# Sorting a mixture-of-experts stage by load: six steps over one ring of 18 weight matrices in place of eight steps over parity slots

### What does this kernel compute?

```python
def hierarchical_moe(h, w_rg, b_rg, w_re, b_re, w1, w3, w2):
    ...
    _, g_sel = lax.top_k(g_logits, 1)
    ...
    top_l, top_i = lax.top_k(e_in, TOPK_IN_GROUP)
    wts = jax.nn.softmax(top_l, axis=-1) * jnp.take_along_axis(p_group, g_sel, axis=1)
    eid = g_sel * EXPERTS_PER_GROUP + top_i
    y = grouped_expert_ffn(xt, eid.reshape(-1), wts.reshape(-1), w1, w3, w2)
```

### What was edited?

All 96 expert matrices now go through one ring of 18 slots, in one list of loads (`LOADS`) of 12 groups, two to a step. Steps 0 to 3 have four experts of 64 slots as before, steps 4 and 5 have eight experts of 32 slots (`tiles`), so six steps hold 32 experts. The first two steps take experts 0 to 7 as they are numbered. The other 24 are sorted by load on DVE (`expert_order`); SP reads the number of each from a list in SBUF before its loads. An expert beyond its 64 or 32 slots would be finished in overflow units of up to 128 slots after step 5. By the counts above, position 16 of the sorted list has 12 tokens and no place is exceeded, so there are none.

Gate and up of an expert lie in one pair of ring slots, and `hidden` multiplies with both in one matmul of 512 columns. A step does all products of its first group (with `down`), then all of the second; before it did the gate and up products of both pairs first. It waits for all gate and up matrices of a group before the first product. The gather uses three banks. From step 2 on the 0/1 matrix comes from each token's place in the sorted order (`destinations`, `place`), with ten DVE instructions where it was four. `destinations` is worked out in step 0 and `overflow_list` between steps 0 and 1, both on DVE. One load, number 16 (`LATE`), has its slot where these keep their numbers; ACT issues it once `overflow_list` is done. The slots that were six separate ones are in the ring as well. The steps are written out, without loops.

In the mixer part the branch weights have a ring of three buffers of their own (`BRAW`, `load_branch`), loaded one unit later than their unit, and the split no longer waits for them. The first six expert loads are issued one per unit from unit 12 on, three more at units 24, 25 and 26, and eight at the end of the part.

```diff
+STEP_SLOTS = 256
+STATIC = 8
+WIDE = 16
+CAP_WIDE, CAP_NARROW = 64, 32
+STEPS = 6
+GROUPS = 2 * STEPS
+RING = 18
...
-        kb_at = NRAW * RAWW
+        RAW = [area(i * RAWW, 8 * 260) for i in range(NRAW)]
+        BRAW = [area(NRAW * RAWW + i * BRW, BRW) for i in range(NRAW)]
+        kb_at = NRAW * (RAWW + BRW)
...
+        RING_PAIRS = [both(EX[:, 0:2 * SLOT]), both(EX[:, 2 * SLOT:4 * SLOT]), both(EX[:, 4 * SLOT:6 * SLOT]),
+                      both(last(2, 2)), both(EX[:, 6 * SLOT:8 * SLOT]), both(EX[:, 8 * SLOT:10 * SLOT]),
+                      both(EX[:, 10 * SLOT:12 * SLOT]), tails, both(last(0, 2))]
+        LATE = 2 * 8
...
+        def tiles(n, pair):
+
+            if n < 4:
+                return [(4 * n + 2 * pair + e, CAP_WIDE * e, CAP_WIDE) for e in range(2)]
+            return [(WIDE + 8 * (n - 4) + 4 * pair + e, CAP_NARROW * e, CAP_NARROW) for e in range(4)]
+
+        LOADS = []
+        for g in range(GROUPS):
+            at = [position for position, _, _ in tiles(g // 2, g % 2)]
+            for position in at:
+                LOADS += [(position, 0, g), (position, 1, g)]
+            LOADS += [(position, 2, g) for position in at]
+        LOAD_OF = {(position, kind): i for i, (position, kind, _) in enumerate(LOADS)}
...
                 if n >= NRAW:
-                    m = n - NRAW
-                    sp.wait_ge(s.w_lo, 2 * m + 2)
-                    if NIN <= m < NIN + NGATE:
-                        sp.wait_ge(s.branch_ps, m - NIN + 1)
-                for dst, src in unit_dmas(n):
-                    sp.dma_start(dst, src).then_inc(raw_in[n % NRAW], 16)
...
+                    sp.wait_ge(s.w_lo, 2 * (n - NRAW) + 2)
+                dst, src = unit_dma(n)
+                sp.dma_start(dst, src).then_inc(raw_in[n % NRAW], 16)
...
+            def load_branch(g):
+
+                if g >= NRAW:
+                    sp.wait_ge(s.branch_ps, g - NRAW + 1)
+                dst, src = branch_dma(g)
+                sp.dma_start(dst, src).then_inc(branch_in[g % NRAW], 16)
...
+                if 0 <= n - 1 - NIN < NGATE:
+                    load_branch(n - 1 - NIN)
...
+                if PREFETCH_AT <= n < PREFETCH_AT + 6:
+                    load_expert(n - PREFETCH_AT, LOADS[n - PREFETCH_AT][0])
                 if n == APART_AT:
...
-                if n == PREFETCH_AT:
-                    for slot in range(DOUBLE):
-                        load_expert(1, slot, 1)
+                if APART_AT <= n < APART_AT + 3:
+                    i = (6, 7, LATE + 1)[n - APART_AT]
+                    load_expert(i, LOADS[i][0])
...
             sp.wait_ge(s.w_lo, 2 * UNITS)
-            for slot in range(6, 9):
-                load_expert(0, slot, 0)
+            for i in (8, 9, 10):
+                load_expert(i, LOADS[i][0])
             sp.wait_ge(s.tile_done, TT)
-            for slot in (0, 1, 9, 10, 11):
-                load_expert(0, slot, 0)
-            sp.wait_ge(s.wsel_ready, TT)
-            load_expert(0, DOUBLE - 1, 0)
...
+            for i in (11, 12, 13, 14, 15):
+                load_expert(i, LOADS[i][0])
...
+            def freed(i):
+
+                _, kind, g = LOADS[i - RING]
                 if kind < 2:
-                    sp.wait_ge((s.gates_ps, s.hid_ps)[kind], n * 2 + 1 + pair)
+                    sp.wait_ge(s.hid_ps, g + 1)
                 else:
-                    sp.wait_ge(s.y_ps, n * 4 + 2 + 2 * pair)
...
+                    sp.wait_ge(s.y_ps, 2 * g + 2)
+
+            for i in range(RING, LOAD_OF[STATIC, 0]):
+                freed(i)
+                load_expert(i, LOADS[i][0])
+            sp.wait_ge(s.order_ready, 1)
+            expert = {}
+            for i in range(LOAD_OF[STATIC, 0], len(LOADS)):
+                position, kind, _ = LOADS[i]
+                if kind == 0:
+                    expert[position] = sp.value_load(LIST[0:1, position:position + 1], min_val=0, max_val=NE - 1)
+                freed(i)
+                load_expert(i, expert[position])
...
             step(0)
-            with act.Fori(1, NQ) as i:
-                step(i)
             act.wait_ge(s.over_ready, 1)
-            count = act.value_load(LIST[0:1, 0:1], min_val=0, max_val=MAXOVER)
+            position, kind, _ = LOADS[LATE]
+            act.dma_start(ring_slot(LATE), (e_gate, e_up, e_down)[kind][position]).then_inc(exp_in[LATE], 16)
+            for n in range(1, STEPS):
+                step(n)
...
+            def expert_order():
+
+                olink(V.scalar_tensor_tensor(KEY, index, -1.0 / 64, CNT, ALU.mult, ALU.add))
+                olink(V.tensor_scalar(KEY[:, 0:STATIC], below(STATIC), -1000.0, -92000.0, ALU.mult, ALU.add))
+                olink(V.tensor_tensor(PAIRWISE, across(KEY), down_to(KEY), ALU.is_gt))
+                olink(V.reduce_sum(POS, PAIRWISE, AXX))
+
+                olink(V.tensor_tensor(PAIRWISE, across(POS), down_to(index), ALU.is_equal))
+                olink(V.tensor_tensor(PAIRWISE, PAIRWISE, across(index), ALU.mult))
+                olink(V.reduce_sum(LF[:, 0:NE], PAIRWISE, AXX))
+                V.tensor_copy(LIST[0:1, 0:NE], LF[0:1, 0:NE]).then_inc(s.order_ready, 1)
...
+            def place(n, part, place):
+
+                after(dve, s.wselt_ps, n * 2)
+                after(dve, s.gather_ps, n * 4)
+                slot = tab("iota")[:, 0:STEP_SLOTS]
+                for t in range(TT):
+                    V.tensor_scalar(SEL[:, t, :], slot, place(0, t), None, ALU.is_equal).then_inc(s.sel_part, 1)
+                    V.tensor_scalar(WSEL[:, t, :], slot, place(0, t), WGT[:, 0, t:t + 1], ALU.is_equal, ALU.mult)\
...
+                    V.scalar_tensor_tensor(SEL[:, t, :], slot, place(1, t), f32(SEL[:, t, :]), ALU.is_equal, ALU.add)\
+                        .then_inc(s.sel_chain, 1)
+                    after(dve, s.wsel_part, part * 4 + 2 * t + 2)
+                    V.tensor_tensor(WSEL[:, t, :], WSEL[:, t, :], WSEL2, ALU.add).then_inc(s.wsel_ready, 1)
...
+            def hidden(n, pair):
+
+                after(pe, s.hid_ready, n * 2 - 1 + pair)
+                for position, _, _ in tiles(n, pair):
+                    arrived(position, 0)
...
                         pe.wait_ge(s.xe_ready, n * 8 + k + 2)
-                    for e in range(2):
-                        w = expert_slot(parity, slot_plan.index((pair, kind, e)))[:, k * FF:(k + 1) * FF]
...
+                        x = xe[:, k, pair * P + at:pair * P + at + width]
+                        ins = mm(bank[pair][at:at + width, :], x, wide(LOAD_OF[position, 0] % RING // 2, k),
                                  start=(k == 0), stop=(k == KD - 1), skip_group_check=True)
-                ins.then_inc((s.gates_ps, s.hid_ps)[kind], 1)
...
+            def step(n):
+
+                more = n + 1 < STEPS
+                hidden(n, 0)
+                if n:
                     scatter(n - 1)
+                hidden_t(n, 0)
                 select_t(n, 0)
-                hidden(n, parity, 0, 1)
+                down(n, 0, 0)
                 select_t(n, 1)
-                hidden(n, parity, 1, 0)
-                hidden_t(n, 0)
-                hidden(n, parity, 1, 1)
-                if gather_next:
-                    gather_part(n + 1, 0)
-                down(n, parity, 0, 0)
+                down(n, 0, 1)
+                hidden(n, 1)
+                if more:
+                    gather_part(n + 1, 0, outputs=n * 4 + 2)
+                    gather_part(n + 1, 1, outputs=n * 4 + 2)
                 hidden_t(n, 1)
-                if gather_next:
-                    gather_part(n + 1, 1)
-                down(n, parity, 0, 1)
-                if gather_next:
-                    gather_part(n + 1, 2)
-                down(n, parity, 1, 0)
-                if gather_next:
-                    gather_part(n + 1, 3)
-                down(n, parity, 1, 1)
```

More of the change, by code:

```diff
@@ L710, in step @@
                         .then_inc(s.hid_t, 1)
-                for pair in range(2):
                     for half in range(2):
@@ L1229, in _, with select_last_static @@
[L1229 to L1231 removed]
+            dve.drain().then_inc(s.o_free, 2)
+            expert_order()
+            def select_last_static():
+                select_quad(1)
+                destinations()
+            step(0, select_last_static, add_previous=False)
+            overflow_list()
+            for n in range(1, STEPS):
+                step(n, (lambda: select_sorted(n + 1)) if n + 1 < STEPS else None)
```

450 lines of the change are left out of this document (257 added, 193 removed).

### What did one profiled run look like?

How to read it: one execution, slowest core, us unless ns; L and a number is a source line. 1 busy time by engine, 2 the same in 40 slices (tenths; PEclk the granted TensorE clock), 3 DMA queues, 4 the chain that set the end, 5 groups by cost and what they waited for, 6 DMA issues and landing times.

```text
span 529.4 us, 8835 instructions
## 1 busy us (share of the span) xinstructions
PE 502.3 (95%) x3475; PEld 378.5 (71%) x3475; DVE 298.5 (56%) x594; ACT 160.9 (30%) x286; POOL 5.8 (1%) x15
## 2 busy tenths in 40 slices
PE   3999999999998999999499999999999999999993
PEld 3999987979998999987476565655656566565641
DVE  3579657867785665663784455444445444445424
ACT  6482654444443454453501101011020101102013
POOL 3100000000000000000000000000000000000000
PEclk9999999999999999999779999999999999999997
DMA  9875449736345596556939999949999999988502
GB/s 300 218 229 160 126 166 378 285 101 195 106 133 166 154 377 201 164 171 249 385 113 399 423 407 405 397 162 354 423 363 425 393 391 423 363 350 315 201 0 83
DMA packets 53586, 141.02 MB, mean 266 GB/s; under 512 B 8395, under 2 KB 39474, under 8 KB 41266
## 3 DMA queue, kind: packets, MB, share of 16 engines
q1 hardware_dynamic: 53266, 140.50, 71.2%
q10 hardware_dynamic: 288, 0.07, 0.1%
HBM read 139.51 MB, written 1.05 MB: 265 GB/s over the span
## 4 chain that ended last, share of the span: by engine, by line
PE 90%; DVE 3%; DMA 3%; ACT 1%; issue 1%; SPq 0%; DVEq 0%; ACTq 0%
PE bank L1577 22%; PE bank L1603 11%; PE bank L1272 8%; PE bank L1273 8%; PE bank L1274 8%; PE bank L1477 5%; PE bank L1539 4%; PE bank L1616 3%; PE bank L1540 3%; PE bank L1258 3%; PE bank L1617 3%; PE bank L1331 2%; DMA expert_slots<-in_w_in 1%; DMA expert_slots<-in_w_branch 1%; PE bank L1495 1%; PE bank L1493 1%
## 5 line engine op out<-in xcount | busy, mean ns | idle before, releaser
L1272 PE MATMUL bank<-act_hi,w_high 128*128 128x256 f32 x384 | 111.9, 291 | 1.5 <-DVE act_lo L768 1.0
L1274 PE MATMUL bank<-act_lo,w_high 128*128 128x256 f32 x384 | 107.9, 281 | 0.0
L1273 PE MATMUL bank<-act_hi,w_low 128*128 128x256 f32 x384 | 107.9, 281 | 0.0
L761 DVE TENSOR_TENSOR w_low<-expert_slots,w_high 128x1024 fp32r<-128x1024 f32 (+4 forms) x63 | 71.9, 1170 | 23.6 <-ACT w_high L551 23.3
L1272 PEld LDWEIGHTS bank<-act_hi,w_high 128*128 128x128 f32 x384 | 72.8, 190 | 3.9 <-DVE w_low L761 2.0
L1577 PE MATMUL bank<-expert_slots,merged_t 128*64 128x256 f32 x640 | 73.3, 382 | 0.0
L551 ACT ACTIVATE w_high<-expert_slots 128x1024 fp32r<-128x1024 f32 (+4 forms) x63 | 61.9, 1020 | 36.5 <-DMA expert_slots<-in_w_branch 11.2
L1273 PEld LDWEIGHTS bank<-act_hi,w_low 128*128 128x128 f32 x384 | 72.4, 189 | 0.6 <-issue 0.2
L1274 PEld LDWEIGHTS bank<-act_lo,w_high 128*128 128x128 f32 x384 | 72.4, 189 | 0.0
L1577 PEld LDWEIGHTS bank<-expert_slots,merged_t 128*64 128x64 f32 x640 | 44.6, 137 | 24.8 <-issue 3.1
L1603 PE MATMUL bank<-expert_slots,scratch 128*64 128x512 f32 x256 | 61.6, 604 | 0.0
(11 more groups left out here) (229 smaller groups left out, 662.4 us busy)
## 6 DMA issues: line engine op xcount, KB each, us to landing
expert_slots<-in_w_exp_down SPq DMA_DIRECT2D x32, 1024.0 KB, 6.9
expert_slots<-in_w_exp_up SPq DMA_DIRECT2D x24, 1024.0 KB, 7.5
expert_slots<-in_w_gate SPq DMA_DIRECT2D x16, 1024.0 KB, 5.7
expert_slots<-in_w_exp_gate SPq DMA_DIRECT2D x16, 1024.0 KB, 13.8
expert_slots<-in_w_in SPq DMA_DIRECT2D x8, 1024.0 KB, 6.9
scratch<-in_w_exp_up SPq DMA_DIRECT2D x8, 1024.0 KB, 9.4
scratch<-in_w_exp_gate SPq DMA_DIRECT2D x8, 1024.0 KB, 12.6
apart<-in_w_exp_gate SPq DMA_DIRECT2D x8, 1024.0 KB, 8.4
```

The costliest lines, as they stand in the source:

```text
L761: ins = V.tensor_tensor(part_slice(WL, q, where), raw, f32(part_slice(WH, q, where)), ALU.subtract)
L1272: mm(dst, wh, xh, start=first, stop=False)
L1273: mm(dst, wl, xh, start=False, stop=False)
L1274: return mm(dst, wh, xl, start=False, stop=last)
```

### How long did it take before?

| | |
|---|---|
| Time, median of 3 runs (lowest to highest) | 530.96 us (530.78 to 530.97) |
| Profiled execution: its own time, span | 531.39 us, 529.4 us |
| PE busy in the span | 502.3 us, 95% |
| DVE, ACT busy | 298.5 us, 160.9 us |
| Read from HBM | 139.51 MB |
| First product of the expert stage starts | 271.6 us into the span |

### Did it help?

The kernel now needs 4.1% less time.

The changed kernel takes **510.63 us** (median of five executions) against 530.96 us before. The ratio is 0.959, with a 95% interval of 0.955 to 0.962: faster by about 4%. That execution took 512.82 us with a span of 510.9, while the four executions that it is one of have a median of 510.37 (507.8 to 512.8). It is thus 2.4 us above its median, which is to be kept in mind where the sum is checked.

What follows compares the result with a forecast made beforehand. PE bounds each wide step, transfers close behind and the bound in steps 4 and 5. The end at 505.4, less 1.4 for the mixer, plus 2.0 around the span gave 506.0 us; forecast 505.7, rounded 506, range 493 to 522.

Steps and rivals of the forecast that it cites:

- The likeliest case: Whole kernel: four column groups at once, transfers as the bound in steps 4 and 5; 498 to 514 us, chance 0.66.
- step 0: First expert step: without a scatter but with hand-overs before the transposes, it takes 29.5 us.
- from `down` to the end of the span: After the last group's `down` starts: 16.9 us to the end, taken from the kernel before.
- The mixer part: Before the expert steps: the split no longer waits for a branch transfer; 1.4 us off, between nothing and 1.9.
- The stall in step 1: Before step 1's first `down`: PE waits 4.6 us for LATE, plus 1.4 for the clock; 6.0 us, bounds nothing to 15.
- The wide steps: Steps with experts of 64 slots: 32.0 us each after step 0, the stall in step 1 apart.
- the queue at 410 us: From step 4 on: loads 60 to 65 under way until about 411.5, then 30 loads of 2.47 us without gap, to 485.6.
- The rule on HBM: Expert loads: a limit of about 358 GB/s would make a matrix take 2.93 us and the time near 520.
- The rival of two column groups: Steps 4 and 5: narrow hidden products take 14.4 us, total 523.5 us; chance 0.12, including anything between two and four.
- The 8.8 us for a narrow group's hidden products: Steps 4 and 5: the skill's narrow-matmul figures give 8.8 us in place of 7.2, the sum about 3 us higher.
- The cold clock at the end: Last group: PE, idle some 10 us, starts at 1.2 GHz; hidden products take 10.2 us instead of 7.2.

Runs made afterwards that it cites:

- without the list: Changed kernel with the 25 DVE instructions that make the overflow list replaced by two, a count of zero written instead: 501.8 us, ratio 0.944.
- the turned ring: Changed kernel with the overflow list made in two parts and LATE's slot first used by load 32 instead of load 16: 502.1 us, ratio 0.946.
- with 36: Changed kernel with 36 matmuls on unused data ahead of the last group's wait for its matrices: 510.5 us, ratio 0.959.
- with 54 matmuls: Changed kernel with 54 matmuls on unused data ahead of the last group's wait for its matrices: 510.2 us, ratio 0.954.
- the turned ring with 36 unused matmuls: The turned ring plus 36 matmuls on unused data ahead of the last group's wait for its gate and up matrices: 498.5 us, ratio 0.941.

### Why was the prediction right, and where its sum was off?

The forecast was 506 us and the time is 510.6, inside 493 to 522, faster as forecast. The likeliest case is the one that happened: four column groups at once, a stall in step 1, and transfers as the bound from step 4 on. Its steps, with the predicted times less the 1.4 us for the mixer part:

| step | predicted | measured |
| --- | --- | --- |
| first hidden products start | 270.2 | 269.9 |
| step 0 | 29.5 us | 28.9 us |
| stall in step 1, clock included | 6.0 us | 9.3 us |
| a wide step | 32.0 us | 31.3 us |
| first narrow hidden products end | 408.9 | 409.4 |
| load 67 lands | 415.0 | 420.8 |
| last up matrix lands | 474.3 | 480.5 |
| last group's hidden products | 10.2 us | 10.0 us |
| from their end to `down` | 2.6 us | 2.4 us |
| from `down` to the end of the span | 16.9 us | 17.9 us |
| span | 504.0 | 510.9 |

Of the 6.9 us between the two spans, 2.4 are this execution's own, by which it lies above its median.

**The mixer part** gave 1.7 us, predicted 1.4; the run with the branch weights as before, which undoes it, starts 1.8 us later.

**The stall in step 1** was right in kind and too small. Less the 1.4 us of the mixer part, the prediction had LATE issued at 309.9 and landing at 316.8, and `down` ready at 312.2. In the trace LATE was issued at 308.76, and `down` would have started 5.2 us after the hidden products' end at 305.9, as it does in step 2 (346.55 to 351.78), at 311.15. Both are about 1.1 us early, which cancels. The mis-sized term is the flight of LATE: 9.6 us, where the prediction took 6.9, the low end of its 6.9 to 13.8. So the wait is 7.3 us instead of 4.6, and the clock behind it costs 2.0 instead of 1.4 (`down` 3.68 instead of 1.94, the transposes 0.25 more). The runs without the list and with the turned ring, both near 502, confirm this sum: nearly all of it comes back at the end.

**The wide steps** were 0.7 us shorter each than predicted. The three and step 0 together make up for 2.7 of the stall's 3.3 us, and the first narrow group ended within 0.5 us of the forecast. Two terms were off and cancelled, which is luck.

**The largest miss is the queue at 410 us.** The prediction let loads 60 to 65 land by 410.1 (411.5 less 1.4), with 2.47 us for each, and all later ones follow without a gap. Load 65 landed at 414.1 and load 67 at 420.8, 5.8 us behind. The rate of 424 GB/s had been read in a window of a full queue, and was counted on from the wide steps' end; there the engines were busy all the time and moved 391 to 403 GB/s, and 320 just after the first narrow group (411 to 415). From 420.8 to 480.5 are 24 loads of 2.49 us: there the predicted 2.47 holds. In other executions with the same wide steps the miss is smaller: from issue to landing load 67 took 10.8 us here, and 9.6, 9.3 and 9.9 in the runs with the branch weights as before, with 36 and with 54 matmuls; the prediction's sum gives it some 5.5 (415.0 less an issue 0.6 us after the hidden products' end at 408.9).

The issues and times to landing show where the rate goes. From load 42 to load 67, five loads (42, 48, 54, 60, 66) were issued when only two others were under way. They landed 3.7, 3.7, 2.7, 3.6 and 4.4 us behind the load before, nearly all others 2.4 to 2.6. In the turned ring each of these loads had at least three others under way when it was issued, none landed more than 2.7 us behind the one before, and the rate is 421 over 80 us. The other engines do the same work there, so their traffic alone does not explain the loss. That the shallow queue causes it is likely but not shown: in the kernel before, three loads issued behind two others (at 382.11, 413.93 and 445.36) landed 2.5 us behind the one before.

**The rule on HBM.** The Trainium skill's "DMA: Bandwidth & Descriptors", section Bandwidth, would have had 358 GB/s bind, and a time near 520. The trace has 421 GB/s from 430 to 450 us; the measurement decides against that figure here.

**The rival of two column groups** was priced at 523.5; the run with two at a time, which forces nearly that, took 518.5. Its mechanism is as described; the pairs overlap by some 2 us a group. The 8.8 us for a narrow group's hidden products that the prediction set beside its own 7.2 did not come either: it was 7.05.

**The cold clock at the end** was sized rightly in the hidden products (10.0 against 7.05), but the prediction put it at nothing in `down`: that took 5.34 us, and 3.64 at full clock in the run with 54 matmuls. These 1.7 us more than cover the 1.0 us by which the prediction's row from `down` to the end is too short.

### What carries over to other kernels?

When a change takes work from the busiest engine, work out for each stage what the next resource needs, and take its rate from a stretch that is loaded in the same way; the best rate was some per cent too high for the stretch before, which came back here as up to 6 us. A buffer that is first busy with something else belongs at the end of the first round of a ring, not in the middle: turning the ring by two slots, with a part of the list put into idle time, took 8 us off without removing any work. Before a halved transfer is taken as a test of a transfer bound, look at which dimension is halved.

### What did the runs show of the hardware?

A load of 64 whole rows of 8 KB took as long as one of 128 rows: 205 GB/s with the DMA engines' share at 1.02, and a packet of 8 KB took 647 ns on average instead of 313 (from 420 to 480 us). Half rows on 128 partitions went at 380 GB/s. "SBUF — State Buffer" of the Trainium skill, section "Door 1: The DMA port swizzle", states the cause: partitions 0 to 63 reach 8 of the 16 ports, with some 218 GB/s as their limit. The two windows agree, 205 against 421.

Four column groups of 32 with 512 columns took 7.05 us for 32 matmuls, where two groups of 64 took 6.87 for 16: four at once cost almost nothing over two (0.18 us).

PE's granted clock fell to 1.2 GHz within an idle stretch of 5.0 us and cost 2.9 us in the 7 us of work after it; a stretch of 2.8 us in the turned ring with 36 unused matmuls left it at 2.4 GHz.
